# Output product of a gated two-branch block: Strassen's scheme over 512-blocks in place of the plain product

## What was changed

m and the output weights W are cut into 2 by 2 blocks of 512. Four-tile products P1 to P7 (each 4 token tiles of 4 feature tiles and three matmuls, 336 matmuls in all) take the place of the eight block products. The left factors are A11, A12, S1 = A21 + A22, S2 = S1 - A11, S3 = A11 - A21, S4 = A12 - S2, A22; the right ones B11, B21, T1 = B12 - B11, T2 = B22 - T1, T3 = B22 - B12, T4 = B21 - T2, B22. Each factor is then split into high and low parts; VectorE makes the S sums, GpSimd the T sums. The results are folded by VectorE in SBUF: C11 = P1 + P2, U2 = P1 + P6, U3 = U2 + P7, C22 = U3 + P5, C12 = U2 + P5 + P3, C21 = U3 + P4. Squares and scalings now read SBUF. All of W is loaded during the merging stage, and the sum of the branches goes to m_all unscaled.

```diff
+OUT_FACTORS = {"P1": ("A11", "B11"), "P2": ("A12", "B21"), "P6": ("S2", "T2"), "P7": ("S3", "T3"),
+               "P5": ("S1", "T1"), "P4": ("A22", "T4"), "P3": ("S4", "B22")}
+OUT_ORDER = ([(name, t) for name in ("P1", "P2", "P6", "P7") for t in range(4)]
+             + [(name, t) for t in range(4) for name in ("P5", "P4", "P3")])
...
@@ sync engine
+                    if d < 2 + HK:
+                        load_out(HK + d - 2)
-                sp.wait_ge(up_done, 4 * KT)
-                for k in range(HK, KT):
-                    sp.dma_start(wo_raw_late[:, k - HK, :], wo_v[:, k, :]).then_inc(wo_loaded[k], 16)
...
@@ GpSimd, after the merging stage (T1 and T3 are made in it)
+            pool.wait_ge(up_done, 4 * KT)
+            pool.wait_ge(*out_summed["T1"])
+            nc.gpsimd.tensor_tensor(OUT_RAW["T2"], W_BLOCK["B22"], OUT_RAW["T1"],
+                                    ALU.subtract).then_inc(out_sum["pool"], 1)
+            pool.wait_ge(*out_summed["T2"])
+            pool.wait_ge(*out_lo["B21"])
+            nc.gpsimd.tensor_tensor(OUT_RAW["T4"], W_BLOCK["B21"], OUT_RAW["T2"],
+                                    ALU.subtract).then_inc(out_sum["pool"], 1)
+            pool.wait_ge(*out_summed["T4"])
+            for name in ("T2", "T3", "T4", "T1", "B22"):
+                pool.wait_ge(*out_hi[name])
+                nc.gpsimd.tensor_tensor(OUT_LO[name], OUT_RAW[name], OUT_HI[name].bitcast(F32),
+                                        ALU.subtract).then_inc(out_low["pool"], 1)
...
@@ ScalarE: the high parts
+            high("B21")
+            keep_first(0)
+            act.wait_ge(*out_summed["T2"])
+            high("T2")
+            keep_first(1)
+            keep_first(2)
+            act.wait_ge(*out_summed["S2"])
+            high("S2")
+            keep_first(3)
...
+            act.wait_ge(out_done, OUT_NUMBER["P6", 3])
+            act.wait_ge(*out_summed["T1"])
+            high("T1")
+            high("B22")
...
@@ VectorE: sums, low parts, folds
+            for k in range(HK):
+                dve.wait_ge(first_hi["A12"], k + 1)
+                nc.vector.tensor_tensor(op_a12[:, 1, k, :], m_all[:, HK + k, 0:BANK], op_a12[:, 0, k, :].bitcast(F32),
+                                        ALU.subtract).then_inc(first_lo["A12"], 1)
+            low("B21")
...
+            for t in range(4):
+                dve.wait_ge(out_done, OUT_NUMBER["P5", t])
+                nc.vector.tensor_tensor(c22[:, t, :], out_u3[:, t, :], out_bank("P5", t),
+                                        ALU.add).then_inc(late_folded, 1)
+                nc.vector.tensor_tensor(out_u2[:, t, :], out_u2[:, t, :], out_bank("P5", t),
+                                        ALU.add).then_inc(late_folded, 1)
+                if t:
+                    scale_row(t - 1)
+                dve.wait_ge(out_done, OUT_NUMBER["P4", t])
+                nc.vector.tensor_tensor(out_u3[:, t, :], out_u3[:, t, :], out_bank("P4", t),
+                                        ALU.add).then_inc(late_folded, 1)
+                dve.wait_ge(out_squared, 3 * t + 1)
+                variance_first(t + 4)
+                dve.wait_ge(out_squared, 3 * t + 2)
+                variance(t + 4)
+                final_root(2 * t, t + 4)
+                dve.wait_ge(out_done, OUT_NUMBER["P3", t])
+                dve.wait_ge(late_folded, LATE_FOLDS["U4", t])
+                nc.vector.tensor_tensor(out_u2[:, t, :], out_u2[:, t, :], out_bank("P3", t),
+                                        ALU.add).then_inc(late_folded, 1)
...
+                scale_row(t + 4)
+                variance_first(t)
+                dve.wait_ge(out_squared, 3 * t + 3)
+                variance(t)
+                if t == 3:
+                    dve.wait_ge(late_folded, LATE_FOLDS["C12", 3])
+                    for half, part in ((1, out_u2), (0, c11)):
+                        nc.vector.tensor_tensor(pre[:, half, :], part[:, 3, :],
+                                                g_post_row[:, half * BANK:(half + 1) * BANK],
+                                                ALU.mult).then_inc(late_folded, 1)
+                final_root(2 * t + 1, t)
+            dve.wait_ge(again_loaded[(NQ - 1) % AGAIN_RING], 16 * ((NQ - 1) // AGAIN_RING + 1))
+            dve.wait_ge(late_folded, LATE_FOLDS["C12", 3] + 2)
+            for half in (0, 1):
+                nc.vector.scalar_tensor_tensor(out=pre[:, half, :], in0=pre[:, half, :], scalar=stat[:, 7, 3:4],
+                                               in1=x_again[(NQ - 1) % AGAIN_RING][:, half, :], op0=ALU.mult,
+                                               op1=ALU.add).then_inc(result_ready["dve"], 1)
@@ TensorE
+            for name, t in OUT_ORDER:
+                left, right = OUT_FACTORS[name]
+                tok = slice(t * P, (t + 1) * P)
+                if t == 0:
+                    for x in (left, right):
+                        pe.wait_ge(*out_lo[x])
+                if name == "P1":
+                    pe.wait_ge(gated, up_number[KT - 2, 1, 1] + 1)
+                elif name == "P2":
+                    pe.wait_ge(e1_copied, t + 1)
+                elif name == "P6":
+                    pe.wait_ge(gated, 4 * KT)
+                elif name == "P7":
+                    pe.wait_ge(early_folded, EARLY_FOLDS["U2", t])
+                elif name == "P5":
+                    pe.wait_ge(early_folded, EARLY_FOLDS["C11", t])
+                elif name == "P4":
+                    pe.wait_ge(early_folded, EARLY_FOLDS["U3", t])
+                else:
+                    pe.wait_ge(late_folded, LATE_FOLDS["U4", t])
+                hi_l, lo_l, hi_r, lo_r = OUT_HI[left], OUT_LO[left], OUT_HI[right], OUT_LO[right]
+                for k in range(HK):
+                    ins = three(out_bank(name, t), hi_l[:, k, tok], lo_l[:, k, tok], hi_r[:, k, :], lo_r[:, k, :],
+                                k == 0, k == HK - 1)
+                ins.then_inc(out_done, 1)
```

More of the change, by code:

```diff
@@ L72 @@
 AGAIN_RING = 3
+OUT_FACTORS = {"P1": ("A11", "B11"), "P2": ("A12", "B21"), "P6": ("S2", "T2"), "P7": ("S3", "T3"),
+               "P5": ("S1", "T1"), "P4": ("A22", "T4"), "P3": ("S4", "B22")}
+OUT_ORDER = ([(name, t) for name in ("P1", "P2", "P6", "P7") for t in range(4)]
+             + [(name, t) for t in range(4) for name in ("P5", "P4", "P3")])
+OUT_NUMBER = {x: n + 1 for n, x in enumerate(OUT_ORDER)}
+EARLY_FOLDS = {(name, t): 4 * x + t + 1 for x, name in enumerate(("C11", "U2", "U3")) for t in range(4)}
+LATE_FOLDS = {(name, t): 4 * t + x + 1 for t in range(4) for x, name in enumerate(("C22", "U4", "C21", "C12"))}
+OUT_ROWS = (4, 0, 5, 1, 6, 2, 7, 3)
+OUT_SLICES = {"A11": 4, "A12": 4, "B11": 2}
+OUT_HIGHS = ("B21", "T2", "S2", "T3", "T4", "S1", "A22", "S3", "T1", "B22", "S4")
+OUT_LOWS = {"pool": ("T2", "T3", "T4", "T1", "B22"), "dve": ("B21", "S2", "S3", "S1", "A22", "S4")}
+OUT_SUMS = {"pool": ("T1", "T3", "T2", "T4"), "dve": ("S1", "S2", "S4", "S3")}
 def steepness(hh):
@@ L342, in merge_steps @@
             steps += [dict(kind="split_up", d=d + 2, half=half) for half in range(2)]
[L343 to L347, removed]
+        if (b, c) == (1, 0) and d in (3, 4):
+            steps.append(dict(kind="split_first", x=d - 3))
+        if (b, c) == (1, 1) and d in (4, 6):
+            steps.append(dict(kind="sum_out", name="T1" if d == 4 else "T3"))
     return steps, {x: n for n, x in enumerate(order)}, pairs
@@ L488, in build, with raw_and_low @@
         ph3 = ExitStack()
-        m_lo = sb("m_lo", [P, KT, SEQ], F32R, on=ph3)
+        def raw_and_low(name, shape, on):
+            once = ExitStack()
+            raw_tile = sb(f"{name}_raw", shape, on=once)
+            once.close()
+            return raw_tile, sb(f"{name}_lo", shape, F32R, on=on)
+        finish = ExitStack()
+        late = sb("late", [P, 2, D_MODEL], on=finish)
+        sb("gap5", [P, HK, BANK], on=finish)
+        pre = sb("pre", [P, 2, BANK], on=finish)
+        finish.close()
+        op_a11 = sb("op_a11", [P, 2, HK, BANK], F32R, on=ph3)
+        op_b11 = sb("op_b11", [P, 2, HK, BANK], F32R, on=ph3)
         sb("gap3", [P, 256], on=ph3)
@@ L494, in build @@
         before_out.close()
[L495 to L506, removed]
+        s1_hi = sb("s1_hi", [P, HK, BANK], F32R, on=ph3)
+        s1_raw, s1_lo = raw_and_low("s1", [P, HK, BANK], ph3)
+        op_b21 = sb("op_b21", [P, 2, HK, BANK], F32R, on=ph3)
+        before_fifth = ExitStack()
+        s2_hi = sb("s2_hi", [P, HK, BANK], F32R, on=before_fifth)
+        s2_raw, s2_lo = raw_and_low("s2", [P, HK, BANK], before_fifth)
+        t2_hi = sb("t2_hi", [P, HK, BANK], F32R, on=before_fifth)
+        t2_raw, t2_lo = raw_and_low("t2", [P, HK, BANK], before_fifth)
+        before_fifth.close()
+        c22 = sb("c22", [P, 4, BANK], on=ph3)
+        t1_hi = sb("t1_hi", [P, HK, BANK], F32R, on=ph3)
+        b22_hi = sb("b22_hi", [P, HK, BANK], F32R, on=ph3)
+        s4_hi = sb("s4_hi", [P, HK, BANK], F32R, on=ph3)
```

(235 more changed lines are left out.)

131 lines of the change are left out of this document (48 added, 83 removed).

## The computation

```python
    merged = (jax.nn.sigmoid(ga + b_gate[i, 0]) * (y_swa @ w_up_swa[i])
              + jax.nn.sigmoid(gf + b_gate[i, 1]) * (y_fox @ w_up_fox[i]))
    h = h + _rmsnorm(merged @ w_out[i], g_post[i])
return h[:, N_META:]
```

## Baseline

| what | value |
|---|---|
| median time of three runs | 819.93 us |
| the profiled execution, its span | 818.9 us |
| TensorE busy | 789.3 us (96%) |
| VectorE busy | 499.4 us (61%) |
| ScalarE busy | 316.1 us (39%) |
| GpSimd busy | 337.6 us (41%) |
| TensorE's share of the chain that ended last | 79% |

### One profiled run, no edit

The page is one execution under the profiler, slowest core; times in us unless marked ns, Lnnn a source line. Parts: engine busy times, 40 slices in busy tenths (PEclk is TensorE's granted clock), DMA queues, the critical chain, the costliest instruction groups (busy, mean ns, idle before and its releaser), DMA issues.

```text
span 818.9 us, 12763 instructions
## 1 busy us (share of the span) xinstructions
PE 789.3 (96%) x4450; PEld 645.7 (79%) x4450; DVE 499.4 (61%) x1065; ACT 316.1 (39%) x648; POOL 337.6 (41%) x287
## 2 busy tenths in 40 slices
PE   4999999999999999999999989999998999999997
PEld 3999999988888888888888866756664788878885
DVE  6835788366777877745746466776778744442222
ACT  6532341333334333333333337666677122231111
POOL 1112213454535535444445325747785244412221
PEclk9999999999999999999999999999999999999999
DMA  9442424469755335344344599999900665352222
GB/s 301 112 123 56 131 66 115 125 164 232 200 151 158 108 96 147 103 123 120 97 134 125 134 243 227 226 222 238 230 2 2 201 184 154 103 205 78 103 79 77
DMA packets 120327, 116.60 MB, mean 142 GB/s; under 512 B 29756, under 2 KB 92044, under 8 KB 120264
## 3 DMA queue, kind: packets, MB, share of 16 engines
q1 hardware_dynamic: 118824, 111.53, 51.4%
q10 hardware_dynamic: 1440, 4.26, 1.3%
HBM read 82.51 MB, written 34.96 MB: 143 GB/s over the span
## 4 chain that ended last, share of the span: by engine, by line
PE 79%; issue 6%; POOL 5%; DVE 3%; DMA 3%; ACT 3%; SPq 1%; DVEq 0%; ACTq 0%; POOLq 0%
PE PS L1888 20%; PE PS L1889 20%; PE PS L1890 20%; PE PS L2136 4%; PE PS L2137 4%; PE PS L2138 4%; POOL acc L1238 3%; PE PS L1997 2%; DMA QBs<-q_dram 2%; PE PS L2059 1%; POOL w_plain L1190 1%; DMA QB<-max_dram 1%; ACT p_fox L1391 1%; PE PS L1910 1%; DMA x_all<-in_x_dram 1%
## 5 line engine op out<-in xcount | busy, mean ns | idle before, releaser
L1169 POOL TENSOR_TENSOR ops<-s_sum,ops 128x512 fp32r<-128x512 f32 x64 | 89.1, 1402 | 106.8 <-ACT ops L1267 106.8
L1888 PE MATMUL PS<-t_hi,ops 128*128 128x512 f32 x256 | 100.1, 391 | 0.0
L1890 PE MATMUL PS<-t_hi,ops 128*128 128x512 f32 x256 | 99.9, 390 | 0.0
L1889 PE MATMUL PS<-t_lo,ops 128*128 128x512 f32 x256 | 99.9, 390 | 0.0
L1169 POOL TENSOR_TENSOR ops<-raw,ops 128x512 fp32r<-128x512 f32 x48 | 65.9, 1373 | 64.1 <-ACT ops L1267 63.7
L1190 POOL TENSOR_TENSOR w_plain<-raw,w_plain 128x1024 fp32r<-128x1024 f32 x10 | 27.4, 2737 | 102.3 <-ACT w_plain L1296 102.3
L1238 POOL TENSOR_TENSOR acc<-acc,p_fox 128x400 f32<-128x400 f32 (+5 forms) x76 | 59.9, 810 | 5.0 <-ACT p_fox L1391 4.0
L1705 DVE TENSOR_TENSOR z_tmp<-u,PS 128x512 f32<-128x512 f32 x48 | 32.9, 686 | 45.7 <-PE PS L1890 26.5
L1391 ACT ACTIVATE p_fox<-PS,neg_c_col 128x512 f32<-128x512 f32 (+5 forms) x112 | 54.4, 537 | 14.7 <-PE PS L2045 10.0
L1267 ACT ACTIVATE ops<-s_sum 128x512 fp32r<-128x512 f32 x64 | 39.6, 623 | 52.6 <-DVE s_sum L1499 46.8
L1890 PEld LDWEIGHTS PS<-t_hi,ops 128*128 128x128 f32 x256 | 48.1, 188 | 10.3
(11 more groups left out here) (207 smaller groups left out, 2137.3 us busy)
## 6 DMA issues: line engine op xcount, KB each, us to landing
raw<-in_w_in_dram SPq DMA_DIRECT2D x34, 512.0 KB, 5.2
q_dram<-stage_b SPq DMA_DIRECT2D x32, 256.0 KB, 2.3
g_dram<-stage_b SPq DMA_DIRECT2D x32, 256.0 KB, 2.0
tanh_g<-g_dram SPq DMA_DIRECT2D x16, 512.0 KB, 4.0
x_all<-in_x_dram SPq DMA_DIRECT2D x8, 512.0 KB, 8.0
raw<-in_w_in_dram SPq DMA_DIRECT2D x16, 256.0 KB, 4.6
z_dram<-stage_b SPq DMA_DIRECT2D x16, 256.0 KB, 2.0
QAs<-q_dram SPq DMA_DIRECT2D x16, 256.0 KB, 8.6
```

The costliest lines, as they stand in the source:

```text
L1169: nc.gpsimd.tensor_tensor(ops[:, i % OPS, 1], op_source(p, name), ops[:, i % OPS, 0].bitcast(F32), ALU.subtract).then_inc(op_ready, 1)
L1888: pe.matmul(dst, hi_w, hi, start=first, stop=False)
L1889: pe.matmul(dst, hi_w, lo, start=False, stop=False)
L1890: return pe.matmul(dst, lo_w, hi, start=False, stop=last)
```

## Timing with the edit

The kernel now needs 1.7% more time.

| what | before | changed |
|---|---|---|
| median time, us | 820.77 (819.88 to 822.13, 4 runs) | 835.09 (833.18 to 837.23, 4 runs) |
| span of the profiled execution, us | 818.9 | 831.3 |
| last gating starts, us | 724.31 | 723.06 |
| from there to the end, us | 94.6 | 108.2 |
| TensorE idle in the output product, us | 0.8 | 16.2 |

The changed kernel is slower: ratio 1.0167, 95% interval 1.0143 to 1.019 (the two medians above give 1.0174, inside it). The row "from there to the end" compares the stretch that the change touches, because the profiled executions reach the output product up to 3 us apart.

The account below looks back on a forecast made before the run. The prediction took the output product of the kernel before as bound by TensorE. Its sum was 819.9 - 11.0 (matmuls) - 0.7 (gating) + 1.5 (late waits) + 3.5 (tail) = 813.2 us, range 810.4 to 817.2.

Parts of the forecast that it names:

- Fewer matmuls: Output product: 336 matmuls instead of 384, at 0.229 us each, take 76.8 us, 11.0 us less.
- no wait for the last gating: Start of the output product: P1 uses banks and parts ready before the last up product, saving 0.7 us.
- A VectorE pass is 2.4 us and a GpSimd pass 4.8 us ... I expect no stall there: Factor passes after the last gating: scaled durations have parts ready by 730, 741, 764 us, wanted at 735, 746, 768.
- The late rounds: Last twelve products: VectorE needs about 9.4 us a round, TensorE 8.2; P3 waits for its bank, 1.5 us in all.
- The tail: After the last matmul: root chain, fold, scaled row, gain products and store take about 9.6 us, 3.5 us longer.
- The strongest way to the other side: GpSimd and VectorE slow each other, P6, P7, P5 late, tail grows: about 823 us; slower by over 0.3%: 0.05.

## Afterwards

### Why the prediction was wrong

The forecast was 813.2 us, faster by 6.7; the kernel took 835.1, slower by 14.3. Point by point:

**Fewer matmuls, 11.0 us, and no wait for the last gating, 0.7 us: right.** In the output product 336 matmuls took the place of 384 at 0.227 to 0.229 us each, and P1's first matmul started at 722.86 us, ahead of the last gating at 723.06.

**"A VectorE pass is 2.4 us and a GpSimd pass 4.8 us ... I expect no stall there": the step that failed.** Each duration is right for an engine alone (2.28 and 4.6 us measured). The forecast laid them side by side on two timelines as if they could run at once. They cannot: where both read two SBUF tensors, each waits out the other's whole instruction, and both show about 6.5 us, the sum of the two less a little. The margins were 5 us before P2, 5 before P6 and 4 before P5; three VectorE passes in a row lost 4.3 us each and four short ones 4.4 together. P6's factor was ready at 755.8 us where the forecast wanted it by 746. TensorE stood 2.7 us before P2's last tile (ScalarE's copy of P1 was queued behind the high part of the late S2) and 7.7 us before P6, and after that pause ran 13 matmuls at about 0.43 us, the clock at its lower level, for another 2.7 us. With GpSimd's seven passes replaced by fills that read nothing, both waits were gone and the kernel took 822.2 us, 12.9 less. With the seven passes moved to VectorE, nothing left out, it took 824.9 us.

**The late rounds (P5, P4 and P3 of one token tile): right that VectorE holds them, wrong in why.** The forecast gave VectorE 9.4 us a round against TensorE's 8.2, and 1.5 us of waits. Measured were 10.6 us a round and 5.8 us of waits. But with the residual additions cut to 16 columns VectorE kept an 8.4 us round and TensorE waited for no fold of it. So the 9.4 was too high: the forecast added up durations, 0.7 us for a fold and 0.74 for a scaling, where the next instruction starts 0.60 and 0.66 us later, and it had both root chains (the one-element instructions from a row's variance to 1/rms) wait for their square, where one did. The other 2.2 us of the 10.6 is the same exclusion: one-element instructions of the root chain lasted 1.07, 0.78 and 0.95 us for about 0.2 beside a residual addition of GpSimd, three in each round.

**The tail: 9.6 us forecast, 11.7 measured** (from the last matmul's end at 819.65 us to 831.3; 6.1 before). One gain product in it took 1.75 us for 0.68, and a root step 1.04 for 0.2, beside GpSimd's last additions. With the residual additions cut to 16 columns and the factor passes in place, the tail was about 8.9 us and the kernel took 828.4 us, 6.7 less.

The sum from the last gating to the end: -11.0 (matmuls) - 0.7 (gating) + 16.2 (TensorE's waits) + 2.7 (lower clock) + 5.6 (tail) = 12.8 us, of 13.6 found between the profiled executions; the 0.8 left was not followed further.

**The strongest way to the other side was the true one.** It was named as GpSimd and VectorE slowing each other while both run long passes, priced at 823 us and given a share of 5% at most. The price did not come out of durations: no meeting of two passes was worked out, and it was taken as a slowing where each pass sits out the other's whole instruction. It had P6, P7 and P5 late by several us each; in the profiled execution P2's last tile and P6 were late, by 2.7 and 7.7 us, and P7 and P5 were not. It left out the lower clock after the pause (2.7 us) and the late rounds, where TensorE waited 5.8 us and the forecast had 1.5. The rows that the durations were scaled from came from moments with the other engine idle. The trace of the kernel before held the warning elsewhere, at the end of its attention stage, in one VectorE operation of one size with two durations (VectorE's timeline, then GpSimd's, 622 to 628 us):

```profile
622.99 1.77 DVE L1801 TENSOR_TENSOR acc<-p_fox 128x512 f32<-128x512 f32 x1
...
627.46 0.63 DVE L1801 TENSOR_TENSOR acc<-acc,p_fox 128x512 f32<-128x512 f32 x1
```

```profile
622.82 1.40 POOL L1238 TENSOR_TENSOR acc<-acc,p_fox 128x512 f32<-128x512 f32 x1 [0.30 <-ACT p_fox L1391]
```

The first starts 0.17 us after GpSimd's addition and ends 0.54 us after it; the second meets none and takes 0.63 us. The forecast looked only at the stretch that the change touches.

**Main cause.** An instruction of VectorE and one of GpSimd that each read two SBUF tensors do not run at once, and the changed kernel puts them side by side from the last gating to the end. With both kinds of GpSimd reading taken away (its seven factor passes made fills, its residual additions cut to 16 columns) the kernel took 813.6 us, 21.5 less. That kernel also leaves out GpSimd's own work, so 21.5 us is the most that the exclusion can cost here and is no estimate of a finished kernel; the seven passes moved to VectorE, with nothing left out, gave 10.2 us of it back.

That 813.6 us is 0.4 from the forecast is partly luck. The kernel before took 821.4 us in the same runs, so the gain is 7.8 us where 6.7 was forecast, and two terms of the forecast were too large: its 1.5 us of waits in the late rounds did not come, and its 9.6 us tail was about 9.0.

That the fewer matmuls save their 11 us when nothing holds TensorE up is shown; that the kernel can be faster than before with all work in place is not: with the factor passes on VectorE and the residual additions on GpSimd it was still 0.45% slower than before. No run tried another place for the residual additions.

### What to carry to other kernels

When a change loads VectorE and GpSimd in the same stretch, list for each instruction how many of its tensor sources are in SBUF; those of VectorE with two go in one queue with GpSimd's instructions that read SBUF (those met here read two tensors), and their durations add. Moving work to the "idle" GpSimd then gains nothing, and here moving seven passes, 16 us of VectorE's time, back to the busier engine saved 10.2 us. Put VectorE's chain where its second source is PSUM, or give GpSimd work that only writes. A slack of 5 us is gone after two such meetings of 4.3 us each, and the pause of TensorE can then cost more than its length: here 7.7 us, and 2.7 more at the lower clock.

### What the runs showed of the hardware

- Two neighbours alternate strictly. A 2,048-element subtraction of VectorE (2.28 us) and one of GpSimd (4.6 us), issued back to back on both engines, each lasted 6.5 us for as long as both had work; the waiting counts as busy time, so VectorE's busy time of 9.93 in 10 us from 742 to 752 us hid an engine that did about a third of it (2.28 of each 6.5).
- The price is what is left of the partner's instruction, not a share of one's own: a VectorE pass of 2.28 us lost 4.3 us beside a GpSimd pass of 4.6, and a one-element VectorE instruction went from 0.2 to 1.07 us beside an addition of 1.3.
- Untouched beside GpSimd's passes: VectorE instructions with one source in PSUM (0.67 us), one-element VectorE instructions with one tensor source (0.15 us), and ScalarE's copies (1.9 us for 2,048 elements). GpSimd's fills (1.82 us) neither waited nor kept VectorE waiting.
- After 7.7 us without a matmul TensorE ran at the lower clock for 13 matmuls, 5.6 us; at the upper level they are 3.0.
